# Hybrid decoder step on one core: gate columns as plain fp32 products, input taken by token halves, stores and buffer clears moved

### What is the reference?

```python
for layer in range(DEPTH):                       # DEPTH = 2
    h = rms_norm(x, norm_gain[layer])
    if layer % 2 == 0:
        qa, ka, va, za, qkv_b, a_b, b_b, z_b = split_even(h @ w_in_even[i])
        o_a = swa_banded(...) * jax.nn.silu(za)  # sliding-window attention
        # gated DeltaNet: g = -exp(a_log) * softplus(a_b + dt_bias), beta = sigmoid(b_b)
        o_b, s_new, dnc_new = gated_deltanet_branch(qkv_b, a_b, b_b, z_b, ...)
        y = jnp.concatenate([o_a, o_b], axis=-1) @ w_out_even[i]
    else:
        y, cf_new = conformer_conv_branch(h, w_in_odd[i], w_out_odd[i], ...)
    x = x + y
return rms_norm(x, final_norm_gain), states
```

### Which lines change?

The gate tile leaves the weight list. Its 16 columns, padded to 32, come as a small array of their own, are multiplied by the norm's gain, and meet the unscaled input in plain fp32 products, four chunks to four groups of 32 output rows; the four sums are added by a selection matrix, and the root is applied after. The input is loaded in two token halves, and norm, split and the first two head tiles go by halves. Gate steps run during tiles 2 and 3 of the first head. At the end the output stores are issued by SP, and half of those of the second token half by ScalarE; before, ScalarE issued all. The clears of the convolution's buffers on GpSimd are moved ahead of a sum. In the second layer's first tiles one sum's place in TensorE's order moves from step 5 to 7, and one activation split goes ahead of a weight split.

```diff
+            for a in range(2):
+                for i in range(8):
+                    if a == 0 and i == 1:
+                        sp.dma_start(par[:], param).then_inc(par_in, 16)
+                        sp.dma_start(wab, w_ab.rearrange("p (k c) -> p k c", c=32)).then_inc(wab_in, 16)
+                    sp.dma_start(full[:, 2 * i:2 * i + 2, token_half(a)],
+                                 x[2 * i:2 * i + 2, :, token_half(a)].rearrange("k p t -> p k t")).then_inc(x_in[a][i], 16)
+                if a == 0:
+                    sp.dma_start(ident, const[:, C_ID:C_ID + P]).then_inc(ident_in, 16)
+                    weights(N_HEAD, first=True)
...
+            for a, first, step in ((0, 0, 1), (1, 1, 2)):
+                for k in range(first, KT, step):
+                    sp.wait_ge(scaled, SCALED_END + KT * a + k + 1)
+                    sp.dma_start(y[k][:, token_half(a)], full[:, k, token_half(a)]).then_inc(fin_stored, 16)
...
+            def gate_columns(a):
...
+                        pe.matmul(gp[rows, 2 + a, 0:HALF], wab[:, k, :], full[:, k, token_half(a)], start=(q == 0),
+                                  stop=(q == 3))
...
+            gate_columns(0)
+            start_sums(0)
+            pe.wait_ge(ident_in, 16)
+            spread_roots(NORM_START, HALF_CHUNKS[0])
+            half_part(0, N_HEAD, 0, False)
+            gate_columns(1)
+            half_part(0, N_HEAD + 1, 0, False, ((2, lambda: start_sums(1)),
+                                                (10, lambda: spread_roots(NORM_START + 1, HALF_CHUNKS[1]))))
+            half_part(0, N_HEAD, 0, True)
+            half_part(0, N_HEAD + 1, 0, True)
+            for n in (N_HEAD, N_HEAD + 1):
+                half_part(0, n, 1, False)
+                half_part(0, n, 1, True)
...
-            for ti in range(4):
+            for ti in (2, 3):
                 for e in range(8):
                     proj((1 + ti) // 2, (1 + ti) % 2, e)
-                    if (ti, e) == (0, 2):
+                    if (ti, e) == (2, 2):
                         gates_by_token()
...
-            half_part(N_VG, 0, False, ((5, lambda: half_sums(1, 1)),))
+            half_part(2, N_VG, 0, False, ((7, lambda: half_sums(1, 1)),))
...
+            start_square(0, 0, KT)
             split_hi(0, 1, 0)
-            act_split(0)
             split_hi(0, 1, 1)
+            start_square(1, 0, 8)
+            for k in range(0, 8):
+                half_split(0, 0, k, k + 1)
+                start_square(1, 8 + k, 9 + k)
+            half_split(0, 0, 8, 12)
+            split_hi(1, 0, 0)
+            half_split(0, 0, 12, KT)
+            split_hi(1, 0, 1)
+            half_split(0, 1, 0, KT)
...
-            half_split(0, 4, 8)
+            half_split(2, 0, 4, 8)
             split_hi(N_VG // 2, N_VG % 2, 1)
-            half_split(0, 8, 12)
+            half_split(2, 0, 8, 12)
             split_hi((N_VG + 1) // 2, (N_VG + 1) % 2, 0)
             post_half(N_OUT0, 1, KT - 1, 1)
+            half_split(2, 0, 12, KT)
             split_hi((N_VG + 1) // 2, (N_VG + 1) % 2, 1)
-            half_split(0, 12, KT)
-            half_split(1, 0, KT)
+            half_split(2, 1, 0, KT)
...
-            store_half(0)
             post_half(N_OUT1, 3, KT - 1, 1)
-            store_half(1)
+            for k in range(0, KT, 2):
+                act.wait_ge(scaled, SCALED_END + KT + k + 1)
+                act.dma_start(y[k][:, token_half(1)], full[:, k, token_half(1)]).then_inc(fin_stored, 16)
...
+            tt(wab, wab, per_row(par[:, P_G0:P_G0 + KT], 32), MUL).then_inc(wab_scaled, 1)
+            start_sum(0, 0, KT)
+            split_lo(0, 1, 0)
+            half_variance(NORM_START, SUMS_START, 0)
+            split_lo(0, 1, 1)
+            half_roots(NORM_START, 0)
+            start_sum(1, 0, EARLY)
+            dve.wait_ge(root_out, NORM_START + 1)
+            for k in range(KT):
+                half_scale(P_G0, 0, k)
+            split_lo(1, 0, 0)
+            split_lo(1, 0, 1)
+            for k in range(0, 8, 2):
+                half_lo_even(0, 0, k)
+            half_variance(NORM_START + 1, SUMS_START + 1, 1)
...
+            for k in range(EARLY, KT):
...
+                tt(ssq[:, th], ssq[:, th], sqb4[k % 4][:, th], ALU.add).then_inc(sq_taken, 1)
+            half_lo_odd(0, 0, 1, 3)
+            inverse_root(NORM_START + 1, slice(3, 6))
...
+                if turn == 1:
+                    for b in range(2):
+                        pool.memset(u_p[b][:, 0:CP], 0.0).then_inc(u_free[b], 1)
+                    pool.memset(pacc, 0.0).then_inc(tap_sum, 1)
                 sum_half(turn, 0)
```

More of the change, by code:

```diff
@@ L46 @@
 N_TILES = N_OUT1 + KT
-C_ID, C_TRI, C_ONE, C_NEG = 0, 128, 256, 384
-C_CAU = 512
+C_ID, C_TRI, C_ONE = 0, 128, 256
+C_NEG = C_CAU = 384
 C_LVL = C_CAU + 256
@@ L56 @@
 C_SEQ4 = C_WIN + W + NT
-N_CONST = C_SEQ4 + NB // 2
+C_AB = C_SEQ4 + NB // 2
+N_CONST = C_AB + 16
 P_G0, P_G1, P_GF = 0, 16, 32
@@ L185 @@
 LOW_LAG = (2, 12, 2, 2)
-HI_BASE = (0, KT, 2 * KT, 4 * KT)
-LO_BASE = (0, KT // 2, KT, 2 * KT)
-SQ_BASE = {1: KT, 3: 2 * KT + 2}
+HI_BASE = (0, 2 * KT, 3 * KT, 5 * KT)
+LO_BASE = (0, KT, 3 * KT // 2, 5 * KT // 2)
+SQ_BASE = {1: 2 * KT, 3: 3 * KT + 2}
 SUM_BASE = {1: 0, 3: KT}
-NORM_START, NORM_VG, NORM_LN, NORM_END = 0, 1, 3, 4
-SUMS_VG, SUMS_MEAN, SUMS_LN, SUMS_END = 2, 4, 5, 6
-SCALED_VG, SCALED_END = KT, 3 * KT
+NORM_START, NORM_VG, NORM_LN, NORM_END = 0, 2, 4, 5
+SUMS_START, SUMS_VG, SUMS_MEAN, SUMS_LN, SUMS_END = 1, 3, 5, 6, 7
+SCALED = (0, 0, 2 * KT)
+SCALED_END = 4 * KT
+EARLY = 3
 X1_STORES = KT + 2
@@ L319, in hybrid_step @@
         mh = mhalf
-        x_in = [sem(f"x_in{i}") for i in range(8)]
+        x_in = [[sem(f"x_in{a}_{i}") for i in range(8)] for a in range(2)]
+        wab_in, wab_scaled, ident_in = sem("wab_in"), sem("wab_scaled"), sem("ident_in")
+        ab_copied, ab_out = sem("ab_copied"), sem("ab_out")
+        sq_taken = sem("sq_taken")
         cst_in, par_in, prev_in = sem("cst_in"), sem("par_in"), sem("prev_in")
@@ L463, in weights @@
                     if not first:
-                        sp.wait_ge(wlo_done, 2 * n + half - 1)
-                    sp.dma_start(w_raw[:, half, :], wt[n, :, half * 1024:(half + 1) * 1024]) \
+                        sp.wait_ge(wlo_done, 2 * (n - N_HEAD) + half - 1)
+                    sp.dma_start(w_raw[:, half, :], wt[n - N_HEAD, :, half * 1024:(half + 1) * 1024]) \
                         .then_inc(raw_in[half], 16)
[L468 to L474, removed]
+            for a in range(2):
[8 more added lines that the diff above has]
+                    weights(N_HEAD, first=True)
+            sp.dma_start(cst[:, C_TRI:N_CONST], const[:, C_TRI:N_CONST]).then_inc(cst_in, 16)
             sp.dma_start(dnc[:, :, 1:9, :], dn_prev).then_inc(prev_in, 16)
-            for n in range(1, N_Q):
+            for n in range(N_HEAD + 1, N_Q):
                 weights(n)
@@ L545, in proj @@
                 if e % 4 == 0:
-                    pe.wait_ge(wlo_done, 4 * m + (2 * s + half + 1))
+                    pe.wait_ge(wlo_done, 4 * m + (2 * s + half - 1))
                 if e == 0 and not (isinstance(m, int) and m == 0):
@@ L590, in sum_channels, with channel_sums @@
                 ins.then_inc(norm_sum, 1)
-            def channel_sums(source, start, stop, chunks=range(6)):
+            def channel_sums(source, start, stop, chunks=range(6), sums=gp[:, 3, :]):
                 for c in chunks:
                     lo = NORM_CHUNKS[c]
-                    ins = pe.matmul(gp[:, 3, c:c + 1], source[:, lo:lo + P], one_col, start=(start and c == chunks[0]),
+                    ins = pe.matmul(sums[:, c:c + 1], source[:, lo:lo + P], one_col, start=(start and c == chunks[0]),
                                     stop=(stop and c == chunks[-1]))
@@ L634, in half_tile, with half_part @@
                             step()
-            def half_part(n, a, low, between=()):
+            def half_part(turn, n, a, low, between=()):
                 m, s = n // 2, n % 2
@@ L658, in half_part @@
                             step()
[L661 to L666, removed]
+            def gate_columns(a):
+                for q in range(4):
+                    if q == 0 and a == 0:
+                        pe.wait_ge(wab_scaled, 1)
+                    for i in (2 * q, 2 * q + 1):
+                        pe.wait_ge(x_in[a][i], 16)
+                    for g in range(4):
+                        k = 4 * q + g
+                        rows = slice(32 * g, 32 * g + 32)
+                        pe.matmul(gp[rows, 2 + a, 0:HALF], wab[:, k, :], full[:, k, token_half(a)], start=(q == 0),
+                                  stop=(q == 3))
@@ new lines, in start_sums @@
+            def start_sums(a):
+                if a == 0:
+                    pe.wait_ge(ones_set, 1)
+                    pe.wait_ge(sq_used, KT)
+                else:
+                    pe.wait_ge(sq_taken, KT - EARLY)
```

(100 more changed lines are left out.)

80 lines of the change are left out of this document (41 added, 39 removed).

### Where does the old version spend its time?

How to read it: one execution, slowest core, us unless ns; L and a number is a source line. 1 busy time by engine, 2 the same in 40 slices (tenths; PEclk the granted TensorE clock), 3 DMA queues, 4 the chain that set the end, 5 groups by cost and what they waited for, 6 DMA issues and landing times.

```text
span 2080.0 us, 38464 instructions
## 1 busy us (share of the span) xinstructions
PE 2016.7 (97%) x16255; PEld 1954.9 (94%) x16255; DVE 1214.1 (58%) x2246; ACT 738.1 (35%) x1256; POOL 691.8 (33%) x654
## 2 busy tenths in 40 slices
PE   4999999999999999999999999999999999999997
PEld 4999999999999988889899999999999999999997
DVE  6545555555553334664533359999999954553334
ACT  5322322222222112553322236555555533342220
POOL 3023123222311212100211137888888850021110
PEclk9999999999999989999999999999999999999998
DMA  5311111111121232411234424333333322223333
GB/s 170 106 42 63 63 62 53 63 63 59 56 69 62 93 122 95 134 52 63 95 127 128 129 83 113 92 92 92 92 92 92 89 82 80 84 68 118 110 107 106
DMA packets 77548, 185.11 MB, mean 89 GB/s; under 512 B 26648, under 2 KB 31576, under 8 KB 77128
## 3 DMA queue, kind: packets, MB, share of 16 engines
q1 hardware_dynamic: 66672, 163.59, 25.4%
q0 software_dynamic: 3504, 9.63, 1.4%
q10 hardware_dynamic: 7200, 9.44, 1.2%
HBM read 163.56 MB, written 19.06 MB: 88 GB/s over the span
## 4 chain that ended last, share of the span: by engine, by line
PE 28%; POOL 15%; DVE 4%; issue 3%; ACT 0%; DMA 0%; POOLq 0%; DVEq 0%
PE acc L553 25%; POOL arena L2196 14%; PE acc L626 2%; DVE full L1515 1%; DVE act_lo L1512 1%; DVE gp L1515 1%; POOL out_cfs L2452 1%; DVE w_lo L1512 1%; DVE arena L1512 1%; PE acc L581 0%; DMA w_raw<-wt 0%; POOL out_cf L2451 0%; PE gp L596 0%; PE acc L654 0%; PE gp L605 0%
## 5 line engine op out<-in xcount | busy, mean ns | idle before, releaser
L553 PE MATMUL acc<-act_hi,w_hi 128*128 128x288 f32 x3968 | 884.9, 305 | 4.5 <-ACT arena L1408 2.1
L553 PE MATMUL acc<-act_lo,w_hi 128*128 128x288 f32 x3968 | 853.3, 297 | 0.0
L553 PE MATMUL acc<-act_hi,w_lo 128*128 128x288 f32 x3968 | 853.1, 297 | 0.0
L553 PEld LDWEIGHTS acc<-act_hi,w_hi 128*128 128x128 f32 x3968 | 638.0, 190 | 25.9 <-issue 15.4
L553 PEld LDWEIGHTS acc<-act_lo,w_hi 128*128 128x128 f32 x3968 | 642.8, 190 | 0.0
L553 PEld LDWEIGHTS acc<-act_hi,w_lo 128*128 128x128 f32 x3968 | 642.5, 190 | 0.0
L2196 POOL TENSOR_TENSOR arena<-arena 128x512 f32<-128x512 f32 (+1 forms) x268 | 386.3, 1442 | 337.8 <-ACT arena L1345 285.1
L1060 ACT ACTIVATE w_hi<-w_raw 128x1024 fp32r<-128x1024 f32 x266 | 279.1, 1054 | 380.8 <-PE acc L553 258.5
L1512 DVE TENSOR_TENSOR w_lo<-w_raw,w_hi 128x1024 fp32r<-128x1024 f32 x266 | 393.1, 1500 | 31.0 <-ACT w_hi L1060 30.1
L1515 DVE SCALAR_TENSOR_TENSOR gp<-arena,par,gp 128x64 f32<-128x64 f32 (+1 forms) x688 | 248.1, 443 | 0.0
L1060 ACT ACTIVATE arena<-arena,par 128x512 f32<-128x512 f32 x240 | 166.7, 720 | 152.5 <-POOL arena L2196 115.4
(11 more groups left out here) (267 smaller groups left out, 1757.0 us busy)
## 6 DMA issues: line engine op xcount, KB each, us to landing
w_raw<-wt SPq DMA_DIRECT2D x266, 512.0 KB, 3.8
full<-x SPq DMA_DIRECT2D x8, 576.0 KB, 8.8
arena<-x SPq DMA_DIRECT2D x16, 288.0 KB, 3.6
arena<-x_scratch SPq DMA_DIRECT2D x16, 288.0 KB, 2.8
out_y<-full ACTq DMA_DIRECT2D x32, 144.0 KB, 1.9
x_scratch<-full ACTq DMA_DIRECT2D x14, 288.0 KB, 4.0
arena<-state_in SPq DMA_DIRECT2D x6, 512.0 KB, 4.5
out_sdn<-arena POOLq DMA_DIRECT2D x6, 512.0 KB, 3.1
```

The costliest lines, as they stand in the source:

```text
L553: ins = pe.matmul(acc[:, s, i, 0:HALF], w[:, s, wk], a[:, k, i * HALF:(i + 1) * HALF], start=(k == 0 and j == 0), stop=(k == KT - 1 and j ...
```

### How long did it take before?

| | before |
|---|---|
| median of 3 runs | 2082.74 us |
| lowest, highest | 2073.99, 2082.99 us |
| profiled execution, its own time | 2081.79 us |
| its span in the profile | 2080.0 us |
| granted TensorE clock, mean | 0.986 |
| PE busy | 2016.7 us (97%) |
| VectorE, ScalarE, GpSimd busy | 1214.1, 738.1, 691.8 us |
| HBM read, written | 163.56, 19.06 MB |

### What was predicted before the run?

TensorE, 97% busy, was taken to bound the kernel. A gain of 10 us at the head, 1.8 and about 1 at the end, in all 13 us, gave 2070 us, range 2063 to 2078.

### What happened to the run time?

The kernel now needs 1.2% less time.

| | before | changed |
|---|---|---|
| median (executions) | 2079.09 us (4) | 2051.78 us (4) |
| lowest, highest | 2073.99, 2082.99 | 2048.16, 2062.19 |
| ratio | | 0.9878, 95% interval 0.9831 to 0.9926 |
| span of the profiled execution | 2080.0 us | 2046.3 us |
| its mean granted clock | 0.986 | 0.994 |

Some of the 27 isn't the change's, as the first experiment shows.

The account below looks back on a forecast made before the run.

Parts of the forecast that it names:

- The gate products' price: Second token half's gate products in TensorE's stream: 32 fp32 products, passes about 0.24 us apart, 7.7 us.
- The change acts only at the two ends, and the clears cost nothing: TensorE is 97% busy, so the change acts only at start and end, where it idles; moved clears got no term.
- Earlier start: Head: the first tile product on TensorE starts near 21 us, ten earlier than before.
- Stall around the second half: Head, second-half products of the first two tiles: some 1.5 us of stall beside 12.8 us of products.
- Removed tile: Head: the gate tile, 96 products or about 12.8 us, leaves TensorE's stream.
- The forecast of the head: Start of kernel: first two head tiles done at 65.5 us against about 75.5 before, a gain of 10 us.
- The end: Kernel's end: ScalarE's last square no longer waits for stores, 1.8 us; store issue halved between two queues, about 1 more.
- The other side: First head: late gate steps on VectorE and second half's root hold TensorE, 15 to 20 us lost, 2088; slower 0.04.

Follow-up runs that it names:

- the first experiment: The changed kernel run again without edit beside the kernel before: medians 2057.69 us (6 executions) against 2074.68 (15), ratio 0.9911.

### Why was the prediction wrong?

The direction was right, and so were the earlier start and the stores that no longer hold up the end; the size wasn't: 2070 us forecast with a range from 2063 to 2078, 2051.78 measured. At equal granted clock the change is worth about 20 us where 13 were forecast. The main cause is the head: the two first head tiles are done at 61.7 us instead of a computed 75.4, and 12.8 us of that lead still stand at 1180 us in profiles of equal clock. Four more come in the second layer, where the moved clears end a wait of 2.1 us, and three from the stores. 20 us off the 2082.74 that the forecast started from would be 2063; the 11 us from there down to 2051.78 belong to the starting number and the clock, not to the change.

- **The gate products' price, forecast as 7.7 us in the stream.** This is the step that failed first. They were priced as 32 passes in series, one every 0.24 us as for plain fp32 products with 128 output rows. They have 32 output rows and go in turn to four groups of them; the price of a pass was right, but four ran at once, 8 steps instead of 32, and all took 2.15 us. With the same products ordered group by group they started in 20 steps of 0.24 us, took 5.48 us, and the tiles ended 3.8 us later. About 2.9 of the 3.8 are the 12 steps more; the rest is not the order: in that execution TensorE's products kept half their later rate some 2 us longer, into the first of these passes. The Trainium skill, page "TensorE: Matmul & The Clock Gate", section on why this matters for your kernels, has it that outputs placed in different groups of 32 partitions run concurrently; the 2.15 against 5.48 us agree.
- **The change acts only at the two ends, and the clears cost nothing.** This failed too. The forecast held that the change acts only where TensorE idles, at the start and the end; it gave the moved clears of the convolution's buffers no term, and 4.0 us of the 20 came between 1180 and 1849 us. In the kernel before the clears came at 1241.85 us; SP's transfer of the convolution's previous columns waited for them, and the next weights stood behind it in the same queue; their high part was made at 1246.74, and TensorE waited 2.14 us. With the clears alone moved the wait was gone and that stretch fell from 673.0 to 668.4 us; with them alone put back in the changed kernel it was 673.1 again, against 668.3. Of the 4.6 us in the kernel before, 2.2 are the wait, 0.8 lie in the tile loop, and 1.5 behind it, where the clock was at its lower level for 3.4 us less; that this last part belongs to the clears isn't shown. Nor does the whole time settle it: with the clears back it was 2059.10 us, about what the changed kernel takes at that clock.
- **Earlier start, forecast 21 us, ten earlier.** It was 22.8, 8.7 earlier than 31.5. With both halves of the input landing together, and the first weights behind them, it was 27.4 and the tiles ended 4.7 us later: loading by halves carries about half of the head start, some 3.15 us through the input and 1.4 through the weights.
- **Stall around the second half, forecast small.** Right. From 22.8 to 61.7 there are 38.9 us; 25.6 are the tiles' products, 2.15 the gates. Most of the rest lies before 34 us: until 30.4 ScalarE, which makes one square and one high part of 0.44 us each per chunk, set the pace of the first tile's hi products, and from there to 33.5 the products themselves started 0.24 us apart instead of 0.13.
- **Removed tile.** 12.8 us of products went and 2.15 came into the stream. The forecast of the head, 65.5, missed by 3.8: 5.5 too many for the gates, less 1.8 for the later start.
- **The end, forecast 2.8 us.** Right: 2.9 with the stores alone, 1.7 of it the square that no longer waits for 16 store issues.
- **The other side, gate steps too late at 2088.** Nothing of it: no wait on them is among TensorE's.
- **The number it started from.** 2082.74 was the median of three executions. Of 15 more executions of the same kernel the median was 2074.68, and the highest 2085.30. The mean granted clock beside each time, 0.986 to 0.995, explains most of the spread: 0.001 is about 1.6 us. Some 7 of the 27 us between the first medians fit that draw: an execution of the changed kernel with low clock between 690 and 810 us had a span of 2060.2 us and one without it 2046.3.

One thing looked like a cause and wasn't. In the changed kernel the second layer's loop runs at a quicker pace. Records of TensorE in 100 us, before and then changed:

```profile
1300.00:1400.00 100.00, 100.00 (x752) 1.00 0.37 93
```

```profile
1300.00:1400.00 100.00, 100.00 (x771) 1.00 0.35 96
```

Over the loop's 30 tiles that is 9.4 us. But most of it is waited out at the loop's end, where VectorE brings up the rear: from the loop's first product to the one that ends the wait it is 408.1 us, against 411.2 in the kernel before and 410.4 with the clears moved. The clock is low just after: what follows took 202.9 us, against 200.6 with the clears moved, and that takes the rest. The wait in the changed kernel, whose window of 1620 to 1640 us had a clock of 0.74:

```profile
1632.77 0.82 PE L569 MATMUL acc<-act_hi,w_hi 128*128 128x288 f32 x2 [7.89 <-DVE arena L1563]
```

The kernel before waited 1.4 us there, and when it had the moved clears, but not the quicker pace, it covered the stretch in 668.4 us, as the changed kernel does in 668.3. That VectorE's work sets the end of the loop, and not TensorE's pace, is read from these waits; no run made VectorE faster.

### What carries over to other kernels?

Small-output products that go in turn to different groups of 32 output rows cost a fraction of their price in series (2.15 us here instead of 7.7); alternate them, and price them by the passes that must follow each other in one group, not by their number. Before calling a moved small instruction free, follow its semaphore into every in-order queue: a transfer that waits for it holds all the weights behind it. Do not take a stretch that got shorter for time won: here a longer wait at the loop's end swallowed most of 9.4 us. Compare times at equal granted clock, and take no starting number from three executions of a kernel whose clock dips come and go.

### What did the runs show of the hardware?

- Plain fp32 products of 288 columns start one pass every 0.24 us in one group of output rows, with 32 output rows as with 128. With four groups of 32 rows in turn, four passes start within 0.02 us of each other, 32 passes in 2.15 us; with four products in a row to each group it was 5.48 us.
- The stream of products has two paces at full granted clock. By the starts in the trace, in the slow one they are 130, 131, 132 and 140 ns apart, over and over, 752 records in 100 us; in the quick one the late fourth is missing and they average 130 ns, 771 records. A kernel stays in one for hundreds of microseconds. The four profiles that had both the new head and the early clears were quick in the second layer's loop; the four others were slow there, and one of those (clears put back) was quick in the output projection. What sets it stays open: the moved clears alone, which also end the stall ahead of that loop, do not bring it.
- The granted clock falls for about 12 us' worth between 690 and 810 us in some executions with and without the change (0.87 in the kernel before, 0.89 in the changed one) and not in others (1.00 in the changed kernel, and in the kernel before with the clears moved), with TensorE busy throughout. It is no property of the change. What sets it stays open.
- After the wait of 7.9 us that ended at 1632.8 us in the changed kernel, the granted clock was at its lower level for 5 us, with 21 products started, and then full:

```profile
1632.80:1637.80 5.00, 5.00 (x21) 0.50 0.00 0
1638.00:1645.00 7.00, 7.00 (x55) 1.00 0.47 150
```

  By that the stall cost some 2.5 us more than its length, an estimate: half of the 5 us.
